# Down-projection of a two-layer MLP in seven block products instead of eight

## The edit

Three quarters of the down-projection take the same seven-product form. The MLP now runs by quarters of `D_FF` in jobs of seven products (84 matmuls): 14 up jobs as before, and 12 down jobs (3 quarters x 4 pairs of output tiles), in place of 6 plain down phases of 16 products each (192 matmuls). The last quarter stays plain. The seven results are no longer put in seven banks: products 0, 2, 4, 6 go on accumulating in one PSUM bank, 1 and 3 in a second, 5 in a third (`CHAIN`). Between two products of a chain the bank is read: in an up job ScalarE copies it (`snap`) after products 0, 1 and 2, and TensorE starts product 2, 3 and 4 only then, and product 6 only after VectorE's read that follows product 4; in a down job VectorE adds the bank to `xT`. The squared activations now need sums of token blocks as well: ScalarE squares them, VectorE makes the sums (`keep`, `t23`, `t4`), ScalarE and GpSimd split them. Weight sums are made for the down jobs too. The ring holds 8 units, and VectorE makes a weight sum one step ahead of its use.

```diff
-EIGHTH = 512
-PAIR = ("A11", "A12", "S2", "S3", "S1", "S4", "A22")
-ORDER = [(what, side) for side in range(2) for what in PAIR]
-SUMS = {0: 1, 1: 2, 2: 3, 3: 4}
-READS = {"A12": 1, "S2": 2, "S3": 3, "S1": 5, "S4": 6, "A22": 7}
-PHASES = [("plain", 0), ("up", 1)]
-for _d in range(6):
-    PHASES += [("down", _d)] + ([("up", _d + 2)] if _d < 6 else [])
-PHASES += [("last", 6)]
-RING = 11
-PER_LOOP = 2 * (len(ORDER) + 8)
+SLICE = 256
+QUARTERS = 4
+PRODUCTS = ("A11", "S1", "S2", "S4", "S3", "A12", "A22")
+CHAIN = (0, 1, 0, 1, 0, 2, 0)
+JOB = len(PRODUCTS)
+PHASES = [("plain", 0)] + [("up", s) for s in (2, 3, 4)]
+for _q in range(QUARTERS - 1):
+    PHASES += [("down", 4 * _q + p) for p in range(4)]
+    PHASES += [("up", s) for s in range(4 * _q + 5, min(4 * _q + 9, 16))]
+PHASES += [("last", 0)]
+BEFORE, BODY, AFTER = PHASES[:4], PHASES[4:12], PHASES[20:]
+PER_LOOP = len(BODY) * JOB
+SEVENS = [phase for phase in PHASES if phase[0] in ("up", "down")]
+EXTRA = 3
+RING = 2 * WSLOTS
...
+    kind, x, m, _ = UNITS[n]
+    if kind in ("plain", "last"):
+        return True
+    if (kind, x % 4) in (("down", 0), ("up", 0)):
+        return m in (0, 3, 6)
+    if kind == "up" and x % 4 != 1:
+        return m in (0, 2, 4, 6)
+    return m in (0, 2, 3, 5, 6)
...
+        HIDDEN = {
+            "A11": (tiles(b11_hi), tiles(b11_lo)),
+            "S1": (tiles(h1_hi), tiles(h1_lo)),
+            "A12": (halves_of(b2_hi, H0, 0), halves_of(b2_lo, H0, 0)),
+            "S4": (halves_of(b2_hi, H1, 0), halves_of(b2_lo, H1, 0)),
+            "S2": ([h23_hi[:, k, 0, :] for k in range(4)], [h23_lo[:, k, 0, :] for k in range(4)]),
+            "S3": ([h23_hi[:, k, 1, :] for k in range(4)], [h23_lo[:, k, 1, :] for k in range(4)]),
+            "A22": (tiles(h4_hi), tiles(h4_lo)),
+        }
...
+            def sum_read(kind, x, m, i):
+                if kind == "down":
+                    pe.wait_ge(s_dn_evac, 7 * x + {2: 1, 3: 2, 4: 3, 6: 4}[m] + 28 * i)
+                elif m < 6:
+                    pe.wait_ge(s_p_copy, 3 * (x - 2) + m - 1 + 12 * i)
+                else:
+                    pe.wait_ge(s_c_ok, c_count(x) + 2 + 12 * i)
+            def operand_made(kind, x, m, k, i):
+                if (kind, x, m) == ("up", 2, 1):
+                    pe.wait_ge(s_t_lo, 12 + k + 1)
+                elif kind == "down" and x % 4 == 0:
+                    side = x + 2 + k // 2
+                    if m == 0 and k == 0:
+                        pe.wait_ge(s_hs_lo, hidden_lo(x + 2, 0) + 20 * i)
+                    elif m == 2:
+                        pe.wait_ge(s_hs_lo, hidden_lo(side, 3 + 2 * (k % 2)) + 20 * i)
+                    elif m == 6:
+                        pe.wait_ge(s_hs_lo, hidden_lo(side, 4 + 2 * (k % 2)) + 20 * i)
+            def seven(kind, x, i=0):
+                for m, what in enumerate(PRODUCTS):
+                    n, c = FIRST[kind, x] + m, CHAIN[m]
+                    out = mlp_bank(BANKS[kind, x, c][0])[:, 0:MH_TOK]
+                    opens = CHAIN.index(c) == m
+                    if opens:
+                        bank_free(kind, x, c, i)
+                    else:
+                        sum_read(kind, x, m, i)
                     lo_made(pe, n, i)
-                    hi, lo = OPERAND[what]
+                    hi, lo = (OPERAND if kind == "up" else HIDDEN)[what]
+                    w_hi_n, w_lo_n = u_hi[place_of(n)], u_lo[place_of(n)]
                     for k in range(4):
-                        if e == 1 and side == 0 and what in ("S2", "S3"):
-                            pe.wait_ge(s_t_lo, 3 * k + (1 if what == "S2" else 2))
-                        elif e == 1 and side == 0 and what == "S1":
-                            pe.wait_ge(s_t_lo, 12 + k + 1)
-                        pe.matmul(out, u_hi[n % RING][:, k, :], hi[k], start=(k == 0), stop=False)
-                        pe.matmul(out, u_hi[n % RING][:, k, :], lo[k], start=False, stop=False)
-                        mm = pe.matmul(out, u_lo[n % RING][:, k, :], hi[k], start=False,
-                                       stop=(k == 3))
+                        operand_made(kind, x, m, k, i)
+                        pe.matmul(out, w_hi_n[:, k, :], hi[k], start=opens and k == 0, stop=False,
+                                  skip_group_check=not opens)
+                        pe.matmul(out, w_hi_n[:, k, :], lo[k], start=False, stop=False, skip_group_check=not opens)
+                        mm = pe.matmul(out, w_lo_n[:, k, :], hi[k], start=False, stop=(k == 3),
+                                       skip_group_check=not opens)
                     mm.then_inc(s_u_done, 1)
...
-            def down(d, i=0):
-                pe.wait_ge(s_hs_lo, 4 * (d + 1) + 8 * i)
+            def down_last():
                 for t in range(8):
-                    n = FIRST["down", d] + t
-                    lo_made(pe, n, i)
-                    for half in range(2):
-                        bank_free("down", d, 2 * t + half, i)
-                        for k in range(4):
-                            down_part(BANKS["down", d, 2 * t + half][0], half, n, 4 * (d % 2) + k, k == 0, k == 3,
-                                      None if k < 3 else s_u_done if half else s_dn0)
...
+            def hidden(side, nth, i=0):
+                q, c = divmod(side, 4)
+                j = 2 * (c % 2) + nth
+                if side < 2:
+                    act.wait_ge(s_c_ok, 2 * (j + 1))
                 else:
-                    act.wait_ge(s_relu, n - 3 + 8 * i)
-                if n >= 2:
-                    act.wait_ge(s_hs_lo, n - 1 + 8 * i)
-                act.activation(relu2[:, q % 2, :], relu[:, q % 2, :], ACT.Square)
-                act.activation(h_hi[:, 4 * (e % 2) + q, :], relu[:, q % 2, :], ACT.Square).then_inc(s_hs_hi, 1)
-            def up(e, i=0):
-                for m, (what, side) in enumerate(ORDER):
-                    n = FIRST["up", e] + m
-                    if what == "A11":
-                        act.wait_ge(s_u_done, n + 1 + PER_LOOP * i)
-                        if e >= 2:
-                            act.wait_ge(s_c_ok, 14 * (e - 1) - 6 + 7 * side + 2 + 28 * i)
-                        elif side == 0:
-                            act.wait_ge(s_t_lo, 16)
-                        act.activation(p_copy[:, side, :], mlp_bank(BANKS["up", e, m][0])[:, 0:MH_TOK], ACT.Copy)\
+                    act.wait_ge(s_relu, 2 * (side - 2) + nth + 1 + 8 * i)
+                x = relu[:, nth, :]
+                if q < QUARTERS - 1 and c < 2:
+                    act.activation(b11_hi[:, j, :], x[:, H0], ACT.Square)
+                    act.activation(keep[:, j, 1, :], x[:, H1], ACT.Square)
+                    act.activation(x[:, H0], x[:, H0], ACT.Square).then_inc(s_sq, 1)
+                else:
+                    hi = b1_hi if c < 2 else b2_hi
+                    act.activation(hi[:, j, :], x, ACT.Square)
+                    act.activation(x, x, ACT.Square).then_inc(s_sq, 1)
+            def hidden_sum(side, nth, n, i=0):
+                q, c = divmod(side, 4)
+                j = 2 * (c % 2) + nth
+                count = hidden_t(side, (nth if c < 2 else 2 * nth + n) + 1) + 12 * i
+                act.wait_ge(s_t_raw, count)
+                if c < 2:
+                    ins = act.activation(h1_hi[:, j, :], keep[:, j, 0, :], ACT.Copy)
+                elif n == 0:
+                    ins = act.activation(h23_hi[:, j, :, :], t23[:, nth, :, :], ACT.Copy)
+                else:
+                    ins = act.activation(h4_hi[:, j, :], t4[nth][:, :], ACT.Copy)
+                ins.then_inc(s_ht_hi, 1)
+            def hidden_step(side, m, i=0):
+                q, c = divmod(side, 4)
+                if m < 2 and (side, m) != (1, 0):
+                    hidden(side, m, i)
+                if q == QUARTERS - 1:
+                    return
+                if c < 2 and m in (2, 3):
+                    hidden_sum(side, m - 2, 0, i)
+                elif c >= 2:
+                    for nth, n in {2: ((0, 0),), 3: ((0, 1), (1, 0)), 4: ((1, 1),)}.get(m, ()):
+                        hidden_sum(side, nth, n, i)
+            def seven(kind, x, i=0):
+                n = FIRST[kind, x]
+                for m in range(JOB):
+                    if kind == "up" and m < 3:
+                        act.wait_ge(s_u_done, n + m + 1 + PER_LOOP * i)
+                        if m == 0 and x > 2:
+                            act.wait_ge(s_c_ok, c_count(x) + 12 * i)
+                        act.activation(snap[:, m, :], mlp_bank(BANKS[kind, x, CHAIN[m]][0])[:, 0:MH_TOK], ACT.Copy)\
                            .then_inc(s_p_copy, 1)
-                    for u in PREPARE["up", e, m]:
+                    for u in PREPARE[kind, x, m]:
                         unit_hi(u, i)
-                    if m == 0 and e == 1:
-                        squares(0, 3)
-                    if m in (6, 8, 13):
-                        squares(e, (6, 8, 13).index(m), i)
```

(189 more changed lines are left out.)

447 lines of the change are left out of this document (209 added, 238 removed).

## The program it belongs to

```python
mix = jnp.concatenate([attn.astype(x.dtype), h], axis=-1)
x = x + mix @ w_out
hn = rmsnorm(x, ln2_w)
x = x + jnp.square(jax.nn.relu(hn @ w_up)) @ w_down
y_prompt = rmsnorm(xp, lnf_w)        # and y_sample the same
```

## Baseline

| what | value |
|---|---|
| time, median of 3 runs | 713.84 us (712.67 to 714.73) |
| span of the profiled execution | 712.2 us |
| TensorE matmul busy | 688.5 us, 97%, 5563 instructions |
| VectorE busy | 452.0 us, 63% |
| ScalarE busy | 296.1 us, 42% |
| GpSimd busy | 313.4 us, 44% |
| TensorE share of the chain that ended last | 76% |
| idle of GpSimd before `h_lo`, waiting for `h_hi` of ScalarE | 167.8 us in the span |

### Its profile

How to read it: one execution, slowest core, us unless ns; L and a number is a source line. 1 busy time by engine, 2 the same in 40 slices (tenths; PEclk the granted TensorE clock), 3 DMA queues, 4 the chain that set the end, 5 groups by cost and what they waited for, 6 DMA issues and landing times.

```text
span 712.2 us, 15199 instructions
## 1 busy us (share of the span) xinstructions
PE 688.5 (97%) x5563; PEld 642.0 (90%) x5563; DVE 452.0 (63%) x894; ACT 296.1 (42%) x568; POOL 313.4 (44%) x229
## 2 busy tenths in 40 slices
PE   6989899999999999999998999999999999999996
PEld 6988778869777777899998999999999999999996
DVE  4497989885342537637688784856748567575133
ACT  6242644545352213236555435244353444334222
POOL 6227998923222244245427707144080431606531
PEclk9999999999999999999999999999999999999999
DMA  7727898844765869743203323313133232423103
GB/s 242 236 84 199 273 295 253 256 125 119 226 198 155 261 187 289 124 148 92 88 1 107 112 79 119 120 60 119 59 118 118 76 101 62 152 84 119 60 1 121
DMA packets 88633, 100.41 MB, mean 141 GB/s; under 512 B 5374, under 2 KB 64338, under 8 KB 88570
## 3 DMA queue, kind: packets, MB, share of 16 engines
q1 hardware_dynamic: 74566, 92.91, 42.1%
q10 hardware_dynamic: 14004, 6.67, 4.1%
HBM read 92.92 MB, written 6.64 MB: 140 GB/s over the span
## 4 chain that ended last, share of the span: by engine, by line
PE 76%; DVE 11%; ACT 4%; issue 3%; POOL 3%; DMA 1%; ACTq 0%; SPq 0%; DVEq 0%; POOLq 0%
PE acc L895 6%; PE acc L896 6%; PE acc L897 6%; PE acc L1399 5%; PE acc L1398 5%; PE acc L1400 5%; PE acc L1364 4%; PE acc L1366 4%; PE acc L1365 4%; PE scr L1399 3%; PE scr L1400 3%; PE scr L1398 3%; PE scr L1364 3%; PE scr L1365 3%; PE scr L1366 3%
## 5 line engine op out<-in xcount | busy, mean ns | idle before, releaser
L895 PE MATMUL acc<-act_hi,w_hi 128*128 128x256 f32 (+1 forms) x416 | 122.0, 293 | 1.2 <-DVE zT L2476 1.2
L1994 POOL TENSOR_TENSOR h_lo<-relu,h_hi 128x520 fp32r<-128x520 f32 x32 | 44.8, 1400 | 167.8 <-ACT h_hi L1785 167.2
L896 PE MATMUL acc<-act_lo,w_hi 128*128 128x256 f32 (+1 forms) x416 | 117.4, 282 | 0.0
L897 PE MATMUL acc<-act_hi,w_lo 128*128 128x256 f32 (+1 forms) x416 | 117.2, 282 | 0.0
L1949 POOL TENSOR_TENSOR prod<-kv,Qb 128x1024 f32<-128x1024 f32 x32 | 85.8, 2716 | 33.6 <-DVE S L2178 17.3
L1484 POOL TENSOR_TENSOR w_lo<-raw,w_hi 128x1024 fp32r<-128x1024 f32 x20 | 47.7, 2386 | 98.0 <-ACT w_hi L1477 98.0
L895 PEld LDWEIGHTS acc<-act_hi,w_hi 128*128 128x128 f32 x416 | 78.3, 188 | 7.2 <-issue 5.0
L896 PEld LDWEIGHTS acc<-act_lo,w_hi 128*128 128x128 f32 x416 | 78.5, 189 | 0.0
L897 PEld LDWEIGHTS acc<-act_hi,w_lo 128*128 128x128 f32 x416 | 78.3, 188 | 0.0
L2495 DVE TENSOR_TENSOR xT<-acc,xT 128x260 f32<-128x260 f32 x64 | 26.3, 425 | 55.1 <-PE acc L1400 55.1
L2476 DVE TENSOR_TENSOR zT<-acc,rstd 128x264 f32<-128x264 f32 (+1 forms) x56 | 23.5, 422 | 49.2 <-PE acc L897 46.6
(11 more groups left out here) (422 smaller groups left out, 2310.9 us busy)
## 6 DMA issues: line engine op xcount, KB each, us to landing
kv<-in_cache_k_dram SPq DMA_DIRECT2D x64, 256.0 KB, 3.5
kv<-in_cache_v_dram SPq DMA_DIRECT2D x64, 256.0 KB, 3.2
raw<-in_w_up_dram SPq DMA_DIRECT2D x16, 1024.0 KB, 5.5
raw_d<-in_w_down_dram SPq DMA_DIRECT2D x12, 1024.0 KB, 5.1
raw<-in_w_in_dram SPq DMA_DIRECT2D x14, 512.0 KB, 5.8
raw<-in_w_in_dram SPq DMA_DIRECT2D x7, 1024.0 KB, 7.5
x_tok<-in_x_prompt_dram SPq DMA_DIRECT2D x8, 512.0 KB, 5.4
raw<-in_w_out_dram SPq DMA_DIRECT2D x4, 1024.0 KB, 7.8
```

Of the source, the lines that this page charges most:

```text
L895: pe.matmul(out, w_hi[:, slot, k, :], hi[k][:, cols], start=(n == 0), stop=False)
L896: pe.matmul(out, w_hi[:, slot, k, :], lo[k][:, cols], start=False, stop=False)
L897: mm = pe.matmul(out, w_lo[:, slot, k, :], hi[k][:, cols], start=False, stop=(n == KT - 1))
L1994: pool.tensor_tensor(h_lo[:, t, :], relu2[:, t % 2, :], h_hi[:, t, :].bitcast(F32), ALU.subtract).then_inc(s_hs_lo, 1)
```

## Measured

Change in run time: +8.7%.

The changed kernel takes 775.30 us (773.51 to 777.40, 4 runs), the kernel before in the same comparison 713.25 us: a ratio of 1.087, 95% interval 1.084 to 1.089. It is 62 us slower, with 144 matmuls fewer.

A forecast was written before the change was run, and what follows sets the result against it. The prediction took TensorE to set the MLP's time: 17.1 us saved by 144 fewer matmuls, 15.4 us given back in waits inside the up jobs, so 712.1 us, between 702 and 721.

The forecast's parts named there:

- 144 matmuls fewer are worth 17.1 us: MLP down-projection: 12 down jobs of 84 replace 6 phases of 192 matmuls; 17.1 us saved, all on the path.
- The durations of VectorE (0.69 us) and GpSimd (1.3 us): MLP jobs: VectorE sums and low parts take 0.69 us each, GpSimd's 34 low parts 1.3 us each.
- and fits: GpSimd in eight jobs of 80 us: low parts plus about 20 us of hidden ones, 64 us, fit.
- ScalarE's third copy of a bank in an up job: Up jobs: copy ends at about 4.9 us, product 4 could start at 4.3; about 0.8 us idle in each of 14.
- VectorE's read of the bank after the fifth product: Up jobs with crossed sums: read ends at about 8.7 us, product 6 could start at 8.0; 0.7 us in 6 jobs.
- the two terms for waits: Up jobs: 14 x 0.8 for ScalarE's copy plus 6 x 0.7 for VectorE's read, 15.4 us given back.
- The way to slower that I named: Up jobs and changes to down: ScalarE and VectorE wait for each other, 28 us against 17, 725 us; chance of slower 0.32.

## Looking back

### Why the prediction was wrong

I had forecast 712.1 us, between 702 and 721; the kernel takes 775.3 us. Point by point, in the order of the argument:

- **144 matmuls fewer are worth 17.1 us: consistent with the runs.** With GpSimd's subtractions inside the jobs replaced by writes, the kernel took 704.1 us against 713.9 us before, a gain of 9.9 us. TensorE was idle there for 5.9 us of the 290 that hold nearly all of the jobs, and for none of the same stretch before, which makes 15.8 of the 17.1 us.
- **The durations of VectorE (0.69 us) and GpSimd (1.3 us) were taken from the kernel before, and each engine was counted alone: this is the step that failed.** I found 64 us of GpSimd in eight jobs of 80 us, "and fits", and had a time for every VectorE operation. But an operation of VectorE with two inputs in SBUF and one of GpSimd that reads SBUF do not run side by side (0.69 us became 1.77 us where they met). The rows that I had would have given a sum: in eight jobs VectorE has 32 weight sums and 22 low parts of 0.69 us, and about 10 us of rectified tiles and hidden sums, 47 us with both inputs in SBUF; with GpSimd's 64 us that is 111 us for 80 us of products. The kernel after retires 1110 matmuls in 180 us, so that the 672 of eight jobs take 109 us. That the two agree so well is partly luck: with all low parts of weights on VectorE the same sum is 91 us, and eight jobs took 110; with a bank for each product it is 111, and they took 104.
- **The main cause of the 62 us is the exclusion of VectorE and GpSimd**, and not the seven products, the shared banks or the load of VectorE. The subtraction of 128x512 on VectorE went from 0.69 to 1.27 us on average. When GpSimd wrote and hardly read, it went back to 0.685 us and the kernel from 775.3 to 704.1 us; GpSimd's load was a fifth smaller there. With all weights' low parts on VectorE, writes for the hidden (squared) activations' low parts, which kept GpSimd busy about as long as the subtractions alone, took the kernel from 764.4 to 711.8 us. A bank for each product gave back only 13 us (762.4 us), with VectorE busy for 179.4 of 180 us. Of the 71 us, about 50 are TensorE idle (55.4 us of 360 in the MLP against 5.9 of 290), and about 18 are slower matmuls: 0.129 us of busy time for each of some 2350 against 0.122, with a granted clock of 0.94 against 1.00; in the 4 us behind an idle time of 5.3 us it was 0.54.
- **ScalarE's third copy of a bank in an up job ends too late by 0.8 us in each of 14, 11.2 us: too large by all of it.** I added ScalarE's mean durations (0.63 us). In the run with GpSimd's writes its operations start 0.53 us apart, and the third copy ends 4.1 us after the first begins, not 4.9. TensorE waited for no copy there, and for 2.9 us in all in the full changed kernel.
- **VectorE's read of the bank after the fifth product is late in the 6 up jobs that also make sums over both token halves, 4.2 us: right in place, and a tenth of what it cost.** In the full changed kernel TensorE waited for this read 11 times, 43 us in all; here the collisions showed. Without GpSimd's reads it was 5.6 us in 6 waits, the longest 1.0 us. So with the exclusion away the two terms for waits, 15.4 us, would still have been 9.8 us too large, and the forecast of 712 us would have missed the 704 us by 8.
- **The way to slower that I named, VectorE and ScalarE falling behind in each up job by 2 us, 725 us:** the place was right, but VectorE fell behind by blocking with GpSimd and not by waiting for ScalarE, and single waits lasted up to 7.5 us.

The Trainium skill, "SBUF — State Buffer", section "Who interferes with whom", states this: "A DVE instruction with two SBUF inputs contends with a GpSimd instruction that reads SBUF, not with one that only writes it". Of the port pair that the two engines share it says that "it's an exclusive lock". This case agrees: the adds with one input in PSUM stayed at 0.42 us, memsets of GpSimd left VectorE at 0.685 us, and a VectorE operation of 0.69 us that met GpSimd's lasted 1.77 us and ended 0.55 us after it. Had I applied it, I would have had to add the two engines up, to the 111 us above.

What stays open is how the 71 us divide between single collisions; this cannot be had by adding up. Taking away first GpSimd's reads for the hidden activations gave 39.7 us and then the weights' 31.5; with the weights off GpSimd the hidden ones gave 52.6 us. Nor is it shown why eight jobs took 110 us where the sum was 91 us.

### What to carry to other kernels

Before work is moved onto GpSimd or VectorE, add up the operations of VectorE that have both inputs in SBUF and those of GpSimd that read SBUF, as if one engine did them. In the kernel before that sum was about 156 us in 200 us of matmuls, and when its weight work was mixed over both engines 154 us in 180: TensorE waited in neither. In the changed kernel it was 111 us for 80 us of matmuls, and with 91 us for 80 the kernel took 735.6 us (GpSimd keeping the weights) and 764.4 us (GpSimd keeping the hidden activations). So here a sum over the time of the matmuls told that the kernel gets slower, whatever the two busy shares said singly, but not by how much. These sums are estimates from counts and durations without collisions. In the kernel before the two took turns in the stretch that was read: GpSimd subtracted while VectorE mostly read results from PSUM, and stood idle for some 25 us while VectorE made weight sums and low parts; such an idle time may be what keeps a kernel fast. Where TensorE waits for a read of VectorE in the middle of a chain, it seems best to keep GpSimd's reads away from the operations just ahead of it: of the 71 us, 39.7 went with some 20 us of such reads in eight jobs, and 31.5 with 44 us of the others.

### What the runs showed of the hardware

- A VectorE operation with both inputs in SBUF and a subtraction of GpSimd lengthen each other: for 128x512, VectorE's 0.69 us became up to 1.8 us, and GpSimd's 1.30 us of the kernel before became up to 1.7 us. VectorE's adds with one input in PSUM stayed at 0.42 us.
- Memsets of GpSimd, about 0.15 us for 64 columns, don't disturb VectorE: its subtraction stayed at 0.685 us with GpSimd busy for 110 of 180 us.
- After an idle time of 5.3 us TensorE's matmuls came 0.22 us apart and not 0.12: the lower of its two clocks, 1.2 and not 2.4 GHz. The row below is of the kernel after; in the eight microseconds after it the granted clock is 1.00 again.

```profile
508.00:512.00 4.00, 4.00 (x22) 4.00 (x21) 3.64 (x6) 0.00 (x0) 1.38 (x2) 0.54 0.02 4
```

- Operations of ScalarE that last 0.63 us each follow one another every 0.53 us, so that a sum of durations overrates a full queue by a fifth. The timeline of the run with GpSimd's writes shows four in a row:

```profile
467.36 0.63 ACT L1838 ACTIVATE w_hi<-raw 128x512 fp32r<-128x512 f32 x1
467.88 0.63 ACT L1855 ACTIVATE b_hi<-relu 128x520 fp32r<-128x520 f32 x1
468.41 0.63 ACT L1856 ACTIVATE relu<-relu 128x520 f32<-128x520 f32 x1
468.94 0.38 ACT L1893 ACTIVATE snap<-scr 128x260 f32<-128x260 f32 x1
```
